# Four stages ahead of attention merged into one, with queries taken from rows selected on the chip

**Trace summary.** One profiled execution on the slowest core, in us unless ns is written; L12 is line 12 of the kernel. 1 busy time (PEld: TensorE's weight loads), 2 busy tenths in 40 slices (PEclk: granted clock), 3 DMA queues, 4 the chain that ended last, 5 costly groups with the idle time before them and its releaser, 6 DMA issues. The chain is left out here.

```text
span 4282.0 us, 71421 instructions; the slowest of 8 cores (4239.7 to 4282.0 us)
## 1 busy us (share of the span) xinstructions
PE 3633.5 (85%) x24004; PEld 1957.6 (46%) x24468; DVE 1418.9 (33%) x2756; ACT 2223.2 (52%) x2931; POOL 1627.5 (38%) x1490
## 2 busy tenths in 40 slices
PE   1988888888445468888888887999999799999999
PEld 1444344444122246666666664444444344444444
DVE  3455645645522233333333331222222111111111
ACT  1576676675433269999999996233333222222221
POOL 3244544544600056565556662222222222222222
PEclk9999999999677789999999998999999899999999
DMA  5875876875342253333432544523231631111110
GB/s 162 79 72 79 69 69 82 78 69 61 42 126 98 92 147 94 62 85 94 102 93 42 108 70 108 162 79 116 82 118 50 195 110 50 50 50 50 45 37 27
DMA packets 304706, 364.27 MB, mean 85 GB/s; under 512 B 110035, under 2 KB 254163, under 8 KB 301284
## 3 DMA queue, kind: packets, MB, share of 16 engines
q1 hardware_dynamic: 271044, 327.95, 35.8%
q0 software_dynamic: 33312, 31.72, 5.3%
HBM read 282.04 MB, written 138.67 MB: 98 GB/s over the span
## 5 line engine op out<-in xcount | busy, mean ns | idle before, releaser
L926 ACT ACTIVATE pt<-pS 128x1024 bf16<-128x1024 f32 x896 | 877.2, 1023 | 93.9 <-PE pS L853 78.0
L883 PE MATMUL pO<-VW,pt 128*128 128x129 bf16 x7168 | 554.8, 220 | 27.9 <-DVE Xo L974 24.4
L883 PEld LDWEIGHTS pO<-VW,pt 128*128 128x128 bf16 x7168 | 475.9, 98 | 220.9 <-issue 39.9
L853 PE MATMUL pS<-Qh,KT 128*128 128x512 bf16 x1592 | 490.4, 379 | 97.7 <-ACT pt L926 77.8
L1558 POOL TENSOR_TENSOR hT<-rr 128x512 bf16<-128x512 bf16 x256 | 270.5, 1059 | 609.5 <-PE pB L1484 340.7
L1484 PE MATMUL pB<-mC,Wup 128*128 128x512 bf16 x2006 | 442.2, 380 | 11.9 <-DMA Wup<-wup_s 9.7
L1497 PE MATMUL pB<-Wdn,hT 128*128 128x512 bf16 x2008 | 441.2, 379 | 2.1
L1011 POOL TENSOR_TENSOR VW<-V,Woff 128x1032 bf16<-128x1032 bf16 x224 | 424.4, 1911 | 17.3 <-PE pO L883 16.4
L1484 PEld LDWEIGHTS pB<-mC,Wup 128*128 128x128 bf16 x2048 | 200.7, 98 | 253.4 <-issue 12.8
L1497 PEld LDWEIGHTS pB<-Wdn,hT 128*128 128x128 bf16 x2048 | 200.4, 98 | 241.6
L243 PE MATMUL pM<-uT,Wk 128*128 128x512 bf16 x1007 | 260.2, 405 | 55.8 <-DVE xl L409 53.9
(11 more groups left out here) (172 smaller groups left out, 5339.0 us busy)
## 6 DMA issues: line engine op xcount, KB each, us to landing
xt<-x SPq DMA_DIRECT2D x64, 512.0 KB, 11.5
v_s<-vst SPq DMA_DIRECT2D x64, 258.0 KB
V<-v_s SPq DMA_DIRECT2D x8, 2064.0 KB, 17.3
kt_s<-kst SPq DMA_DIRECT2D x16, 1024.0 KB, 7.2
xtA<-xo SPq DMA_DIRECT2D x8, 2048.0 KB, 12.6
KT<-kt_s SPq DMA_DIRECT2D x8, 2048.0 KB, 10.2
Fq<-fq_s SPq DMA_DIRECT2D x64, 256.0 KB, 4.9
xtC<-xo SPq DMA_DIRECT2D x8, 2048.0 KB, 10.9
```

What stands on the lines that cost most here:

```text
L853: r = e.matmul(pS[n % 2][:, b, :], lhsT=KT[h % 2][:, kb * 128:(kb + 1) * 128], rhs=Qh[h % 2][:, i * 512:(i + 1) * 512], start=True, stop=True)
L883: r = e.matmul(acc[bank][:, m % 2, :], lhsT=pt[n % RING][:, b, m * 128:(m + 1) * 128], rhs=VW[n // 4 % VRING][:, 2 * (n % 4) + b, :], star ...
L926: e.activation(out=pt[n % RING][:], in_=pS[n % 2][:], func=AF.Exp).then_inc(S.aP, 1)
```

**Timings so far.**

| | us |
|---|---|
| median of 3 runs | 4285.07 |
| lowest, highest | 4283.28, 4745.85 |
| profiled execution, its own time | 4283.51 |
| its span (slowest core), granted TensorE clock there | 4282.0, 0.949 |
| PE busy | 3633.5 (85%) |
| ACT busy | 2223.2 (52%) |
| POOL busy | 1627.5 (38%) |
| DVE busy | 1418.9 (33%) |
| first matmul of the first projection | 92.39 |
| first matmul of the queries stage's first transposes | 1186.38 |
| last group of queries begins | 1458.82 |
| first matmul of attention | 1516.93 |

**Reference program.**

```python
u = rms_norm(x, norm_mix_g)
proj = u @ w_in
x_lru, g_lru, q, k, v, gates, f_logit = jnp.split(proj, cuts, axis=-1)

xa = causal_depthwise_conv(x_lru, conv_w, conv_b)          # 4 taps
ha = rg_lru(xa, lru_wa, lru_ba, lru_wx, lru_bx, lru_lambda)  # h = a*h + b along the sequence
ya = (jax.nn.gelu(g_lru) * ha) @ w_branch_a

log_f = jax.nn.log_sigmoid((f_logit + forget_b).astype(jnp.float32))
ob = fox_attention(qh, kh, vh, log_f).reshape(B, S, D_ATTN)  # causal, decay from cumsum(log_f)
yb = ob @ w_branch_b

g_a, g_b = jnp.split(jax.nn.sigmoid(gates), N_BRANCH, axis=-1)
x = x + (g_a * ya + g_b * yb) @ w_out
m = rms_norm(x, norm_mlp_g)
x = x + jnp.square(jax.nn.relu(m @ w_up)) @ w_down
return rms_norm(x, norm_final_g)
```

**Patch.** The constants, queries and decay stages are gone and the front stage does their work. A tile has 28 slots: the last four make the tile's queries, 16 matmuls of 256 columns each, from `uown`, the core's own 256 of the 512 normalised rows, which DVE selects with the two 0/1 columns of `selt` (`select_u`). The weights are loaded by cast in the transfer from float32 in DRAM to bf16 on chip, queued by GpSimd (`cast_load`), into space that holds keys, values and queries of head 0 later; the norm's gain is applied when the transposed rows leave PSUM. The recurrence of a tile runs in two halves of four channel chunks: gates in slots 8 to 11 and 16 to 19, square root, scan and selection in 12 to 15 and 20 to 23, with `Abuf`, `A2buf` and `Tbuf` at half size and one `xl` in place of two. Transposes and their evictions move from slots 17 to 20 to 14 to 17. The decay is computed while the last tile's recurrence runs, and attention's loads for head 0 are issued in the front stage. Normalised rows, queries and states are stored tile by tile, 256 rows each.

```diff
-def stage_constants(nc, es, g, A):
...
+        uown = sb("uown", [128, KC, 256], BF16)
...
-        xl = [sb("xl%d" % i, [128, KC, 515], BF16) for i in range(2)]
+        qst = sb("qst", [128, NH, 256], BF16)
+        xl = sb("xl", [128, KC, 515], BF16)
         xa = [sb("xa%d" % i, [128, 512], BF16) for i in range(KC)]
-        Abuf = sb("Abuf", [128, KC, 512], F32)
-        A2buf = sb("A2buf", [128, KC, 512], F32)
-        Tbuf = sb("Tbuf", [128, KC, 512], BF16)
+        Abuf = sb("Abuf", [128, 4, 512], F32)
+        A2buf = sb("A2buf", [128, 4, 512], F32)
+        Tbuf = sb("Tbuf", [128, 4, 512], BF16)
...
+        def gate_at(q):
+
+            return q - 8 if 8 <= q < 12 else q - 12 if 16 <= q < 20 else None
+
+        def scan_at(q):
+
+            return q - 12 if 12 <= q < 16 else q - 16 if 20 <= q < 24 else None
...
             def project(t, q):
-                n = 24 * t + q
+                n = 28 * t + q
                 u = uT[t % 2]
                 if q == 0:
                     e.wait_ge(S.vU, 4 * t + 4)
+                if t == 0:
+                    if q == 0 or q == 4:
+                        e.wait_ge((S.wk0, S.wk1)[q // 4], 16)
+                    if q == 8:
+                        e.wait_ge(S.wv, 32)
+                    if q == 16 or q == 20:
+                        e.wait_ge((S.wx0, S.wx1)[(q - 16) // 4], 16)
+                    if q == 24:
+                        e.wait_ge(S.wq, 32)
                 if n >= 3:
                     proj_done(e, n - 3)
...
+                    if q == 24:
+                        e.wait_ge(S.vS, 2 * t + 2)
+                    for b in range(2):
+                        h = 2 * (q - 24) + b
+                        for kc in range(KC):
+                            r = e.matmul(pM[n % 3][:, b * 256:(b + 1) * 256], lhsT=Wq[:, kc, h * 128:(h + 1) * 128], rhs=uown[:, kc, :], start=(kc == 0), stop=(kc == KC - 1))
...
+                for q in range(28):
                     if t < NT:
                         project(t, q)
                         if 8 <= q < 16 and q % 2 == 1:
...
                     if t >= 1:
                         if q < 8:
                             conv(t - 1, q)
-                        elif q < 16:
-                            gates(t - 1, q - 8)
-                    if t + 1 < NT and 17 <= q < 21:
-                        transposes(t + 1, q - 17)
+                        elif gate_at(q) is not None:
+                            gates(t - 1, gate_at(q))
+                    if t + 1 < NT and 14 <= q < 18:
+                        transposes(t + 1, q - 14)
...
+                    if t == NT and q == 1:
...
+                    if t == NT and q == 9:
+                        e.wait_ge(S.vOw, 3)
+                        for k in range(2):
+                            r = e.transpose(out=pM[2][:, k * 128:(k + 1) * 128], in_=xt[1][:, k * 128:(k + 1) * 128], identity=g.identf[:])
+                        r.then_inc(S.pX, 1)
...
+                        elif gate_at(q) is not None:
+                            gates(t - 1, gate_at(q))
+                        elif scan_at(q) is not None:
+                            if q == 12 and t + 1 < NT:
+                                root(t + 1)
+                            mult(t - 1, scan_at(q))
+                    elif q == 12:
+                        root(t + 1)
                     if t + 1 < NT:
                         if q < 4:
                             squares(t + 1, q)
-                        if q == 16:
-                            root(t + 1)
-                        if 16 <= q < 20:
-                            norm(t + 1, q - 16)
-                    if t < NT and q == 23:
+                        if 12 <= q < 16:
+                            norm(t + 1, q - 12)
+                    if t < NT and q == 19:
                         e.wait_ge(S.vZ, 4 * t + 4)
                         e.activation(out=g.E[:, 4 * t:4 * t + 4, :], in_=zt[:], func=AF.Exp, scale=-1.0).then_inc(S.aE, 1)
+                    if t == NT and q == 19:
...
-                e.tensor_copy(out=uT[t % 2][:, :, tb * 128:(tb + 1) * 128], in_=pT[k % 2][:]).then_inc(S.vU, 1)
+                e.tensor_tensor(out=uT[t % 2][:, :, tb * 128:(tb + 1) * 128], in0=pT[k % 2][:],
+                                in1=g.vecT[:, :, V_G1].unsqueeze(2).to_broadcast([128, KC, 128]), op=ALU.mult).then_inc(S.vU, 1)
+
+            def select_u(t, part):
+
+                u = uT[t % 2][:].rearrange("p c (m two r) -> p c m two r", two=2, r=128)
+                o = uown[:].rearrange("p c (m r) -> p c m r", m=2)
+                if part == 0:
+                    e.wait_ge(S.vU, 4 * t + 4)
+                    if t >= 1:
+                        e.wait_ge(S.pG, 28 * t)
+                        e.wait_ge(S.du, 16 * t)
+                    for c in range(KC):
+                        r = e.tensor_scalar(out=o[:, c], in0=u[:, c, :, 0], scalar1=g.selt[:, 0:1], scalar2=None, op0=ALU.mult)
+                    r.then_inc(S.vS, 1)
+                else:
+                    e.wait_ge(S.vS, 2 * t + 1)
+                    for c in range(KC):
+                        r = e.scalar_tensor_tensor(out=o[:, c], in0=u[:, c, :, 1], scalar=g.selt[:, 1:2], in1=o[:, c], op0=ALU.mult, op1=ALU.add)
+                    r.then_inc(S.vS, 1)
...
+            def decay(q):
...
+                elif q == 4:
+                    e.wait_ge(S.dk, 16 * NT)
+                    for i in range(1, NOWN):
+                        o = 4 * i * (i - 1)
...
+                        if q in (18, 19):
+                            if t == 0 and q == 18:
+                                e.wait_ge(S.cx, 32)
+                            select_u(t, q - 18)
                     if t + 1 < NT:
                         if q == 6:
                             mean(t + 1)
-                        if q == 16:
+                        if q == 12:
                             recip(t + 1)
-                        if 17 <= q < 21:
-                            u_copy(t + 1, q - 17)
+                        if 14 <= q < 18:
+                            u_copy(t + 1, q - 14)
+                    if t == 0:
+                        if q < 16:
+                            for b in range(2):
+                                oc, k = divmod(2 * q + b, 4)
...
+                    if t == NT:
+                        decay(q)
                     if t >= 1:
-                        if 8 <= q < 16:
-                            gated(t - 1, q - 8)
-                        elif q >= 16:
-                            scan(t - 1, q - 16)
+                        if gate_at(q) is not None:
+                            gated(t - 1, gate_at(q))
+                        elif scan_at(q) is not None:
+                            scan(t - 1, scan_at(q))
...
+            def cast_load(dst, c0, sem0, sem1):
+                e.dma_start(out=dst[:, :, 0:512], in_=chunks(g.win_d[:, c0:c0 + 512])).then_inc(sem0, 16)
+                e.dma_start(out=dst[:, :, 512:1024], in_=chunks(g.win_d[:, c0 + 512:c0 + 1024])).then_inc(sem1, 16)
+
             def halo(t, oc):
-                wait_xl(e, t, oc)
-                e.tensor_copy(out=xl[1 - t % 2][:, oc, 0:3], in_=xl[t % 2][:, oc, 512:515]).then_inc(S.gHal, 1)
+                e.wait_ge(S.pL, 24 * t + oc + 1)
+                e.tensor_copy(out=xl[:, oc, 0:3], in_=xl[:, oc, 512:515]).then_inc(S.gHal, 1)
...
+            cast_load(Wk, C_K, S.wk0, S.wk1)
+            e.memset(g.onesf[:], 1.0).then_inc(S.gOn, 1)
+            e.dma_start(out=Wf[:], in_=chunks(g.win_d[:, C_F:C_F + NH])).then_inc(S.wf, 16)
+            cast_load(Wv, C_V, S.wv, S.wv)
+            e.memset(xl[:, :, 0:3], 0.0).then_inc(S.gIni, 1)
             e.memset(vst[:, :, :, 128], 1.0).then_inc(S.gIni, 1)
-            for t in range(NT + 1):
+            e.memset(BDa[:], 0.0).then_inc(S.gIni, 1)
+            e.memset(BDx[:], 0.0).then_inc(S.gIni, 1)
+            cast_load(Wx, C_XL, S.wx0, S.wx1)
+            cast_load(Wq, C_Q, S.wq, S.wq)
+            e.wait_ge(S.gIni, 4)
...
+            e.wait_ge(S.bd, 64)
+            for t in range(1, NT + 1):
...
+                if t == NT - 1:
+
+                    e.wait_ge(S.pG, 28 * t + 8)
+                    e.wait_ge(S.dk, 16 * NT)
+                    e.dma_start(out=A.KT0, in_=g.kt_s[:, 0, :]).then_inc(g.dh0, 16)
+                    e.wait_ge(S.pG, 28 * t + 16)
+                    e.wait_ge(S.dv, 64 * NT)
+                    e.dma_start(out=A.V0, in_=g.v_s[0]).then_inc(g.dh0, 16)
+                if t < NT:
+                    e.wait_ge(S.vS, 2 * t + 2)
+                    e.dma_start(out=g.ut_s[:, :, t * 256:(t + 1) * 256], in_=uown[:]).then_inc(S.du, 16)
+                if t == NT:
+                    e.wait_ge(S.dq, 16 * NT)
+                    e.dma_start(out=A.Q0, in_=g.q_s[:, 0, :]).then_inc(g.dh0, 16)
+                    e.wait_ge(S.vFq, 1)
```

(28 more changed lines are left out.)

**Forecast.** Up to attention the kernel was taken as a chain of stages, PE busy 88% of the front's tiles; -64 -390 +75 +160 +10 = -209 gave about 4075 us. Predicted 4070 us, 4005 to 4145 us 8 times in 10.

**Outcome.** Run time went down by 5.4%.

The changed kernel takes 4070.12 us (median of 3; 4066.86 to 4455.9) against 4285.07 us: ratio 0.9458, 95% interval 0.9388 to 0.9528 (the quotient of the two medians is 0.950, inside it). Its profiled execution took 4070.12 us, with a span of 4068.3 us. The highest times of all kernels here are runs in which a die ran at a lower granted clock; the ratios leave them out.

The account below looks back on a forecast made before the run.

Parts of the forecast that it names:

- The first projection: Start of the kernel: with the constants stage gone, it can start near 28 us instead of 92, -64 us.
- The way from the front to attention: Front's end at 1127 us to attention at 1517: -390 us, with an estimated 75 us remaining for recurrence tail and start.
- The front was to grow by 170 us: Front stage: 16 tiles at 10 us more each, +160, and +10 for the first tile's wait for later weights.
- The first tile was to wait 10 us for weights: Front's first tile: it waits for later weights, +10 us.
- A tile was to take 75 us: Each of the front's 16 tiles: from about 65 us to 75 us, +160 us in all.
- The matmuls: Four added query slots per tile: 64 matmuls of 256 columns, 7.3 us per tile.
- the other term: Slots 12 to 15: scans share DVE's queue with value evictions, about 4 us per slot, 2.5 us lost per tile.
- DVE was to get some 8 us more work per tile: DVE in the front: selection, query evictions and dearer eviction of transposed rows, some 8 us per tile.
- Halving the recurrence: Front's recurrence: halves, with single buffers and smaller stores, could make PE wait in every phase; at 90 us per tile, 4300 us.
- What follows attention's start: Attention and all behind it: expected unchanged.
- The strongest way to the other side: Front: PE waits for DVE or the store queue; 90 us per tile, 4300 us; slower by over 2%: 0.02.

Follow-up runs that it names:

- run 27: No run label: the words are from "had already run 27 us behind the last projection", said of the last tile's recurrence in the kernel before.

**Why the prediction was right, and where its steps were not.**

The main cause of the 215 us is that queries are made inside the front from rows already on the chip. With queries in a separate stage again and all else as changed, the profiled execution took 4200.32 us in place of 4070.12, and attention started 130.5 us later, out of the 220.3 us that the change had gained up to there. The rest, by the starts of attention: 42.8 us are the recurrence in halves (1469.9 us whole against 1427.1 in halves, both with separate queries), and 47.0 us are the early start and the decay and head 0's loads under the front's tail (1516.9 before against 1469.9). These are starts on each kernel's slowest core; by the mean of the two middle cores of each kernel the three parts are 112.8, 48.1 and 48.5 us. The last part is a bundle: of it only the early start was tried, and holding the projections back until all weights are in moved attention's start by 23.1 us.

Point by point:

- The first projection was expected at 28 us in place of 92. It came at 25.99 us.
- The way from the front to attention was to shrink from 390 to 75 us, a net of -315 us. This is the largest term that was mis-sized. The 390 us were counted from 1127 us, where the last tile's recurrence of the kernel before had already run 27 us behind the last projection, so from the last projection on 102 us were allowed; it took 62.0 us, 40 less. The trace before had the size: its recurrence ended at 1160.8 us, 34 us behind 1127. After, the recurrence ends 57.4 us behind the last projection (at 1292.0 us), attention starts 4.6 us later, and the decay's DVE work, some 8 us, runs while ACT and PE are still in the convolution and the first gates.
- The front was to grow by 170 us, 10 per tile and 10 more in the first. It grew by 201 us: 163.3 in the later 15 tiles (10.9 each, since their mean before was 64.2 us) and 37.7 in the first. These 31 us too few and the 40 us too many above cancel, so it is in part luck that the total came within 5 us.
- The first tile was to wait 10 us for weights, beside 10 us for its query slots. It grew from 45.1 to 82.8 us, of which 9 to 10 us are the query slots; the two longest waits are 17.3 us for the query weights and 8.7 us for the value weights. Loading paces this tile: with every projection held until all weights are in, they land at 76 us, and the kernel is only about 30 us slower.
- A tile was to take 75 us, and it took 75.05. That step was right in its total and wrong in two of its terms, which cancelled. The matmuls were right: 64 of them take 2 x 3.65 = 7.3 us. The step that failed is the other term, that scans in the slots of the value groups would lag and lose 2.5 us per tile. The eight value slots take 18.1 us in both kernels, and no value group waits for DVE. The lag comes out in the last twelve slots, where transposes, selection and the second half's scans share DVE's queue with the evictions of the recurrence's input: per tile PE waits there 2.8 us before transposes, 2.9 us before the last groups of that input and 3.8 us before the query groups. The queries cost 13.3 us per tile in all (75.05 against 61.75 with separate queries), so 6.0 us beside the matmuls: 4.4 us are more waits (10.3 against 5.9 us), and about 1.4 us are clock (PE is busy 64.4 against 55.7 us, 8.7 us more, of which 7.3 are the matmuls). Of the 6.0 us, 3.5 go when selection alone is left out (71.6 us per tile, 4026.84 us in all).
- DVE was to get some 8 us more work per tile. It got about 10: 6.5 for selection, 1.4 for query evictions, 2.1 for the dearer eviction of transposed rows (4 x 534 ns).
- Halving the recurrence was counted as a cost, and it is a gain of 3.1 us per tile: 61.75 us in halves, 64.84 us whole. A row of eight scans held the eviction that PE needs, PE idled 4.3 us once per tile, and the group of eight matmuls behind that ran in 3.57 us in place of 1.89. With rows of four, PE's longest wait for DVE was 1.6 us and the granted clock of the stretch rose from 0.95 to 1.00. In the changed kernel, with its query slots and selection, it is 0.97 to 0.98. So the tile went from 64.7 us by +13.3 and -3.1 to 75 us, where +7.3 and +2.5 had been forecast. (The two differences share the run with halves and separate queries, so their sum is no check of its own; it holds because the tile with the whole recurrence and separate queries, 64.84 us, is the tile before.)
- What follows attention's start was expected unchanged; it grew from 2765.1 to 2771.7 us, none of it in attention itself (1134 us to the branches' first matmul in both). The cores of one execution differ by more than that.
- The strongest way to the other side was a tile of 90 us through DVE or the store queue. The first half of it exists, at 10.3 us of PE waits per tile (7.2 before); the stores were never seen ahead of a matmul in the list of waits.

The Trainium skill, page "TensorE: Matmul & The Clock Gate", section "Part 1: The HAM clock gate (the "warmup" mystery)", lists two states of the array's clock that one will see, a low and a high one, chosen by how busy PE has lately been. The trace agrees: 3.57 us against 1.89 us for the same eight matmuls is near the factor of two between them, and the slow groups stand right behind waits of PE, of 4.3 us with rows of eight scans and of 2.1 to 2.9 us in the changed kernel. The Trainium skill, page "PSUM — Partial Sum Buffer", section "Engine vs sequencer instructions", says that the queues of VectorE and ScalarE are strictly first in, first out; by that rule an eviction can't pass a scan issued ahead of it. The trace agrees: PE's 4.3 us wait for `xl` stands behind the row of eight scans, and with rows of four its longest wait for `xl` is 1.1 us.

**What to carry to other kernels.**

A stage that runs again over data that an earlier stage had on the chip costs its own loads, norm and low clock, here 288 us from the first transposes to the last eviction for work that costs 13.3 us in each of 16 tiles, 213 us, when merged. When one engine both runs long chains and evicts PSUM for the matmul engine, break the chain into shorter rows and put other slots between them, and look at the group behind each wait, since a wait can cost the clock as well as itself: here, in the steady front, waits of at most 1.6 us never did, waits of 2.1 to 2.9 us did in some tiles and not in others, and the 4.3 us wait did in every tile looked at. A forecast that hits its total should still be taken apart by term, since here two wrong terms of 3 to 4 us per tile hid each other, and so did two of 31 and 40 us up to attention.

**What had not been expected of the hardware.**

The same front with scans in rows of four ran at a granted clock of 1.00 on all eight cores, with rows of eight at 0.95 on all eight, although PE's busy share differs little (703.35 and 692.73 us of 780). The slow groups stand behind one idle stretch of 4.3 us in each tile of 65 us. A long stretch isn't needed: in the changed kernel a wait of 2.15 us was followed by query groups that took 5.32 us in one tile and 3.65 us in another.

Eight half-width weight loads with a cast landed at 76 us when no projection ran beside them, and at 99 to 112 us when the first tile did. The transfers and the tile's own loads and stores share the DMA engines; which of them slows the weights wasn't tried.

The DMA share of the steady front fell from 0.72 to 0.46 on the traced cores while the packets per microsecond rose (57,237 in 600 us before, 70,940 in 600 us after, with 73 and 78 GB/s). Within the kernel before alone it ranges from 0.52 to 0.72 over the cores at 74 to 75 GB/s. With a steady part that runs the same instructions, the kernel that waits for all weights showed 0.63. So this share is no measure of load by itself; its cause stays open.
